# A hybrid attention layer: the window branch's exponentials in pairs of heads, between two of the global branch's, with the maximum subtracted on VectorE

## The chip, the cores and the metric

One Trainium2 chip, eight cores. Each core runs the same program on one of eight sequences (batch 8), with no traffic between the cores. The metric is the device time in microseconds (us) of the slowest core. TensorE's clock has two levels here, 1.2 and 2.4 GHz; the profile gives the granted share of the full one.

## The reference, cut to what matters

```python
h = rms_norm(x, g_pre) * (1 + scale) + shift            # x: 2048 tokens x 1024
qa, ka, va, ga, qb, kb, vb, gb = split(h @ w_in)
# A: global attention, 8 query heads of 64, 2 key/value heads, all 2048 keys
oa = softmax(qa kaT / 8) va * silu(ga)
# B: window attention, 8 query heads, 2 key/value heads, 128 queries against 3 x 128 keys
s = qb kbT / 8 + bias                                    # masked outside +-128
m = maximum(max(s, axis=-1), sink)
e = exp(s - m)
p = e / (sum(e, axis=-1) + exp(sink - m))
ob = p vb * silu(gb)
y = concatenate([oa, ob]) @ w_out
x = x + gate * rms_norm(y, g_post)
```

## The kernel before, in words

The program of each engine is written out by hand, in order; semaphores tie them together. After a first part (normalisation, projections of q, k and v with their rotation) comes the attention loop, and after it the output projection.

The attention loop has 128 steps m (`nM`). One step holds two iterations of A, i = 2m and 2m + 1. An iteration of A is one pair of query heads (hp), 512 queries (qc) and 128 keys (kb). TensorE computes two score tiles of 128 keys x 512 queries (lines 686 and 687) into a pair of PSUM banks, banks 0 and 1 for even i and 2 and 3 for odd i; ScalarE takes the exponential of both in one instruction of 128 x 1024 (line 917); TensorE multiplies the result by V in 16 matmuls a step (line 701), accumulating over 16 kb. The scores of i wait for the exponential of i - 2 (`s_exp`), because that empties their banks.

Eight steps belong to one query block n = m // 8 of B, a step to one of its eight heads, h = m % 8. I call eight such steps a block. TensorE makes the head's scores in bank 7 (line 773); it waits there for VectorE to have read the scores of the head before (`s_ttr`). VectorE adds the bias, takes the minimum of the negated scores and writes them to `s4` (line 1172). ScalarE takes exp(-(s) + nm) with `nm` as its bias, heads 0 and 1 of each four without (line 932) and heads 2 and 3 with a sum of the row (line 934, with a read of the accumulator), and one small exponential for the sinks of four heads (line 938). GpSimd adds up the rows of heads 0 and 1 by halving (`pool_b_fold`, lines 512 and 516); VectorE finishes the sum and takes its reciprocal (`dve_b_den`, lines 1184 to 1190); GpSimd multiplies (`pool_b_norm`, line 523, two instructions for each four heads); VectorE transposes (line 1207), a DMA rearranges, and TensorE multiplies by V much later (`bpv`, line 782).

`work[m]` lists what else is done in step m: half of a projection of 128 features for the gates or for B's queries (four matmuls, line 745; VectorE copies the result out at lines 1139 and 1144, ScalarE takes a tanh at line 924 and VectorE finishes the gate at line 1149), a transpose of A's output (line 711), `bpv`, or the output gate (line 753). In blocks 1 to 12 every odd step but the last of its block has a half projection. At the end of a block VectorE also divides A's output by its sums (`dve_a_norm`, lines 1120 and 1125).

TensorE's order in a step is what the prediction uses most:

```python
            for m in range(nM):
                if m + 1 < nM:
                    pe_a_qk(e, 2 * m + 2)
                    pe_a_qk(e, 2 * m + 3)
                pe_b_qk(e, m // 8, m % 8)
                pe_a_pv(e, 2 * m)
                pe_a_pv(e, 2 * m + 1)
                for k, a, b, part in work[m]:
```

So the scores of iteration 2m + 3 stand in front of all other work of step m, and wait for the exponential of 2m + 1.

## Time and profile before

| what | us |
|---|---|
| median of 3 runs (541.8 to 543.3) | 543.28 |
| the profiled execution | 541.46 |
| its span on the slowest core (core 2) | 539.8 |
| ScalarE busy | 408.1 |
| TensorE (matmul) busy | 443.6 |
| VectorE busy | 341.0 |
| GpSimd busy | 234.4 |

The time that lies around the span is 1.7 us. The attention loop takes the stretch from 133.8 us, A's first exponential, to 466.4 us, its last one; the output projection ends the span. A busy share over the whole span mixes these stages. In rows of the timeline "x2" merges two instructions that follow each other; engine instructions overlap a little, so what counts for a pace is the distance from one start to the next, not the duration.

### The profile page before, as it was taken

The page shows a single profiled execution, that of the slowest core. Times are in us where ns is not written, and L with a number is a line of the kernel's source. Part 1 is how long each engine was busy: PE and PEld are TensorE (multiplying, and loading weights), DVE is VectorE, ACT ScalarE, POOL GpSimd, SP SyncE. Part 2 cuts the span into 40 slices and gives each one's busy share as a digit, 9 for nine tenths or more (in the row PEclk, how much of TensorE's full clock was granted, in tenths as well). Part 3 has the DMA queues.
Part 4 walks back from the last instruction along what each step waited for, and adds up shares of the span by engine and source line. Part 5 has one row for each costly group of instructions (what it writes and reads, how often), then busy time and mean ns, then how long its engine had stood idle before and what let it go on. Part 6 is the DMA issues. An engine that isn't in the chain of part 4 may idle for free.

```text
span 539.8 us, 13329 instructions; the slowest of 8 cores (534.2 to 539.8 us)
## 1 busy us (share of the span) xinstructions
PE 443.6 (82%) x4044; PEld 223.8 (41%) x4102; DVE 341.0 (63%) x745; ACT 408.1 (76%) x674; POOL 234.4 (43%) x267
## 2 busy tenths in 40 slices
PE   0058599998898889889999888899889787889993
PEld 0043355543344444444444444444444344434441
DVE  0086879961266666767666767666776747556775
ACT  1224864454899999999999999999999889634442
POOL 0323598581133654554654553654564447510000
PEclk9998699999889899999999999999999979889998
DMA  8999875429002123124223213324466767657973
GB/s 232 321 341 326 287 169 192 140 69 170 1 2 71 47 82 118 60 61 109 74 76 118 60 60 101 80 79 117 101 159 135 186 129 174 122 155 229 308 244 156
DMA packets 49560, 76.44 MB, mean 142 GB/s; under 512 B 6594, under 2 KB 36050, under 8 KB 48596
## 3 DMA queue, kind: packets, MB, share of 16 engines
q1 hardware_dynamic: 42212, 61.91, 36.4%
q0 software_dynamic: 6304, 13.47, 12.6%
q8 instruction: 36, 0.59, 0.5%
q10 hardware_dynamic: 976, 0.21, 0.2%
q14 instruction: 32, 0.26, 0.2%
HBM read 60.18 MB, written 22.56 MB: 153 GB/s over the span
## 4 chain that ended last, share of the span: by engine, by line
PE 40%; ACT 23%; issue 17%; DMA 7%; DVE 7%; POOL 2%; ACTq 1%; SPq 1%; DVEq 0%; POOLq 0%
ACT big L917 15%; PE psum L799 10%; PE psum L686 7%; PE psum L701 5%; PE psum L745 5%; PE psum L632 5%; DMA big<-onehot 4%; DMA big<-w_v 3%; ACT big L934 3%; PE psum L668 2%; DVE big L1172 2%; ACT big L932 2%; PE psum L773 2%; PE psum L654 1%; DVE big L1072 1%
## 5 line engine op out<-in xcount | busy, mean ns | idle before, releaser
L917 ACT ACTIVATE big<-psum 128x1024 bf16<-128x1024 f32 x256 | 256.8, 1097 | 7.2 <-PE psum L687 7.2
L523 POOL TENSOR_TENSOR big<-big 128x768 bf16<-128x768 f32 (+1 forms) x64 | 89.7, 1424 | 148.8 <-DVE big L1190 148.8
L686 PE MATMUL psum<-big 64*128 64x512 bf16 x256 | 96.8, 387 | 33.8 <-ACT big L917 30.2
L1172 DVE CUSTOM_DVE_ANT_0 big<-psum,big 128x384 f32<-128x384 f32 (+1 forms) x128 | 76.2, 595 | 69.3 <-PE psum L773 69.1
L687 PE MATMUL psum<-big 64*128 64x512 bf16 x256 | 98.9, 395 | 0.0
L701 PE MATMUL psum<-big 128*128 128x65 bf16 x2048 | 88.1, 196 | 1.4 <-ACT big L917 0.6
L701 PEld LDWEIGHTS psum<-big 128*128 128x128 bf16 x2048 | 72.2, 99 | 38.9 <-issue 38.0
L745 PE MATMUL psum<-big 128*128 128x512 bf16 x308 | 84.0, 391 | 2.6 <-issue 0.4
L686 PEld LDWEIGHTS psum<-big 64*128 64x128 bf16 x256 | 23.1, 93 | 116.0 <-issue 115.8
L799 PE MATMUL psum<-big 128*128 128x512 bf16 x250 | 56.9, 386 | 0.6 <-issue 0.3
L516 POOL TENSOR_TENSOR big<-big 128x192 f32<-128x192 f32 (+5 forms) x96 | 40.6, 423 | 14.0 <-POOL big L512 0.4
L934 ACT ACTIVATE big<-big 128x384 f32<-128x384 f32 (+1 forms) x64 | 43.8, 685 | 1.9 <-DVE big L1172 1.9
L932 ACT ACTIVATE big<-big 128x384 f32<-128x384 f32 (+1 forms) x64 | 43.5, 679 | 1.4 <-DVE big L1172 1.4
L860 ACT ACTIVATE big<-psum 128x1024 bf16<-128x1024 f32 x16 | 16.4, 1024 | 36.3 <-PE psum L799 36.3
L773 PE MATMUL psum<-big 64*128 64x384 bf16 (+1 forms) x128 | 41.3, 323 | 1.2 <-DVE big L1172 1.1
L632 PE MATMUL psum<-big 128*128 128x512 bf16 x157 | 37.2, 389 | 2.6 <-DVE big L1080 2.1
L512 POOL TENSOR_TENSOR big<-big 128x384 f32<-128x384 f32 (+1 forms) x32 | 31.0, 969 | 18.5 <-ACT big L932 18.3
L799 PEld LDWEIGHTS psum<-big 128*128 128x128 bf16 x256 | 25.3, 100 | 32.2 <-issue 4.0
L1144 DVE COPY big<-psum 128x512 f32<-128x512 f32 x32 | 22.1, 691 | 26.0 <-PE psum L745 26.0
L745 PEld LDWEIGHTS psum<-big 128*128 128x128 bf16 x352 | 29.1, 100 | 22.1 <-issue 2.4
L1207 DVE STREAM_TRANSPOSE big<-big 128x768 f32<-128x768 f32 (+1 forms) x32 | 29.9, 935 | 2.7 <-POOL big L523 2.7
L1051 DVE SCALAR_TENSOR_TENSOR big<-psum,big 128x1024 f32<-128x1024 f32 x15 | 19.2, 1283 | 15.2 <-ACT big L864 15.2
(117 smaller groups left out, 605.1 us busy)
## 6 DMA issues: line engine op xcount, KB each, us to landing
big<-x SPq DMA_DIRECT2D x28, 512.0 KB, 7.2
bscr<-big SPq DMA_DIRECT2D x28, 384.0 KB, 2.3
big<-bscr SPq DMA_DIRECT2D x112, 96.0 KB, 2.3
big<-w_ada SPq DMA_DIRECT2D x4, 2048.0 KB, 24.0
out<-big SPq DMA_DIRECT2D x15, 512.0 KB, 4.4
big<-w_col POOLq DMA_DIRECT2D x13, 256.0 KB, 6.1
big<-big SPq DMA_DIRECT2D x80, 32.0 KB, 2.9
big<-w_q SPq DMA_DIRECT2D x2, 1024.0 KB, 9.8
```

Of the source, the lines that this page charges most:

```text
L523: e.tensor_tensor(out=P4[hb][:, c0:c1, :, :, t].rearrange("p c g j -> p g c j"), in0=s4[hb].rearrange("p (g t) (c j) -> p t g c j", t=2, c ...
L632: mm = e.matmul(bank(b), Wqkv[:, kc, c0:c0 + 128], hT[:, kc, tsl], start=(kc == 0), stop=(kc == KC - 1))
L686: e.matmul(bank(sL), QKA[lo, 4, ksl], QKA[lo, hp, qsl], start=True, stop=True)
L687: e.matmul(bank(sU), QKA[hi, 4, ksl], QKA[hi, hp, qsl], start=True, stop=True).then_inc(s_qk, 1)
L701: mm = e.matmul(bank(OB[u])[:, 66 * t:66 * t + 65], pt[:, u, 128 * t:128 * t + 128], V66[:, 4 * kb + u, 0:65], start=(kb == 0 and t == 0), ...
L745: mm = e.matmul(bank(6), wslot[slot][:, kc, :], hT[:, kc, nt * 512:(nt + 1) * 512], start=(kc == 0), stop=(kc == KC - 1))
L773: e.matmul(bank(7)[:, 0:128 * (c1 - c0)], QB[parts, j, qsl], KB[parts, ksl], start=True, stop=True).then_inc(s_bqk, 1)
L799: mm = e.matmul(bank(b0 + n), GT[:, ch, tb * 128:(tb + 1) * 128], woslot[SLOT_WO[ch]][:, n * 512:(n + 1) * 512], start=(ch == 0), stop=(ch ...
L917: e.activation(out=PT[i % 4], in_=psum[:, sL:sL + 2, :], func=AF.Exp, scale=0.125).then_inc(s_exp, 1)
L932: e.activation(out=t, in_=t, func=AF.Exp, scale=-1.0, bias=nm[:, 8 * n + h:8 * n + h + 1]).then_inc(s_bex, 1)
L934: e.activation(out=t, in_=t, func=AF.Exp, scale=-1.0, bias=nm[:, 8 * n + h:8 * n + h + 1], accum_out=den[:, 8 * n + h:8 * n + h + 1]).then ...
L1172: e.tensor_tensor_reduce(out=s4[hb][:, h % 4, jsl], in0=bank(7)[:, 0:128 * (c1 - c0)], in1=BT[:, h, jsl], scale=-0.125, scalar=nsink[:, h: ...
```

## The change

The maximum is subtracted on VectorE, one head at a time (`dve_b_sub`, new, line 1193), so ScalarE's exponential of B needs no bias of its own and takes two heads in one instruction. It no longer sums rows. In full blocks the second of the two instructions for four heads takes the four sinks along, which now lie behind the four rows in `s4_sink`. ScalarE issues it only in odd steps, between A's exponentials of 2m and 2m + 1, for the heads of steps m - 3 and m - 2. GpSimd halves the rows of all four heads, twice two heads and then two more levels for four; VectorE sums what is left (16 elements for each 128 keys, for four heads, before 8 for two heads). `dve_b_den` and the second transpose of a block stand one step later.

```diff
@@ act_program
             for m in range(nM + 2):
                 if m < nM:
                     act_a_exp(e, 2 * m)
+                if m >= 3 and m % 2 == 1:
+                    act_b_exp(e, (m - 3) // 8, (m - 3) % 8 // 4, (m - 3) % 4 // 2)
+                if m < nM:
                     act_a_exp(e, 2 * m + 1)
-                if 1 <= m <= nM:
-                    act_b_exp(e, (m - 1) // 8, (m - 1) % 8)
@@ act_b_exp
-            e.wait_ge(s_ttr, 8 * n + h + 1)
-            if h % 4 < 2:
-                e.activation(out=t, in_=t, func=AF.Exp, scale=-1.0, bias=nm[:, 8 * n + h:8 * n + h + 1]).then_inc(s_bex, 1)
-            else:
-                e.activation(out=t, in_=t, func=AF.Exp, scale=-1.0, bias=nm[:, 8 * n + h:8 * n + h + 1], accum_out=den[:, 8 * n + h:8 * n + h + 1]).then_inc(s_bex, 1)
-            if h % 4 == 3:
-                i0 = 8 * n + h - 3
-                e.wait_ge(s_bts, 2 * n + h // 4 + 1)
-                e.activation(out=es[:, i0:i0 + 4], in_=es[:, i0:i0 + 4], func=AF.Exp).then_inc(s_bes, 1)
+            k = 2 * (2 * n + hb) + half
+            heads = s4[hb][:, 2 * half:2 * half + 2, 128 * c0:128 * c1]
+            sinks = s4_sink[hb][:, 1536:1540]
+            e.wait_ge(s_bsub, 2 * k + 2)
+            if half == 1:
+                e.wait_ge(s_bts, 2 * n + hb + 1)
+                if c1 - c0 == 3:
+                    heads = s4_sink[hb][:, 768:1540]
+                else:
+                    e.activation(out=sinks, in_=sinks, func=AF.Exp, scale=-1.0).then_inc(s_bex, 1)
+            e.activation(out=heads, in_=heads, func=AF.Exp, scale=-1.0).then_inc(s_bex, 1)
@@ dve_program
+                if m < nM and m % 2 == 1:
+                    dve_b_sub(e, G, k8 - 1)
+                if 3 <= m < nM + 3 and (m - 3) % 4 == 3:
+                    dve_b_den(e, (m - 3) // 8, ((m - 3) % 8) // 4)
                 if m < nM:
                     dve_b_scores(e, G, k8)
+                if m < nM and m % 2 == 1:
+                    dve_b_sub(e, G, k8)
...
-                if m >= 2 and m - 2 < nM and (m - 2) % 4 == 3:
-                    dve_b_den(e, (m - 2) // 8, ((m - 2) % 8) // 4)
-                if m >= 8 and k8 in (0, 3):
-                    dve_b_tr(e, G - 1, k8 // 3)
+                if m >= 8 and k8 in (0, 4):
+                    dve_b_tr(e, G - 1, k8 // 4)
@@ new function
+        def dve_b_sub(e, n, h):
+            c0, c1 = keys(n)
+            t = s4[h // 4][:, h % 4, 128 * c0:128 * c1]
+            e.wait_ge(s_ttr, 8 * n + h + 1)
+            e.tensor_scalar(out=t, in0=t, scalar1=nm[:, 8 * n + h:8 * n + h + 1], scalar2=None, op0=ALU.subtract).then_inc(s_bsub, 1)
@@ pool_b_fold
-            x, y = s4[hb][:, 0:2, :], fold[hb]
-            e.wait_ge(s_bex, 4 * f + 2)
-            if n >= 1:
-                e.wait_ge(s_btr, 2 * n + hb - 1)
-            e.tensor_tensor(out=y[:, :, 0:w], in0=x[:, :, 128 * c0:128 * c0 + w], in1=x[:, :, 128 * c0 + w:128 * c0 + 2 * w], op=ALU.add).then_inc(s_fold, 1)
-            for k in range(3):
+            x, y = s4[hb], fold[hb]
+            for half in range(2):
+                hs = slice(2 * half, 2 * half + 2)
+                e.wait_ge(s_bex, n_bex(2 * f + half) + 1)
+                if half == 0 and n >= 1:
+                    e.wait_ge(s_btr, 2 * n + hb - 1)
+                e.tensor_tensor(out=y[:, hs, 0:w], in0=x[:, hs, 128 * c0:128 * c0 + w], in1=x[:, hs, 128 * c0 + w:128 * c0 + 2 * w], op=ALU.add).then_inc(s_fold, 1)
+            for k in range(2):
```

TensorE's order and the DMA queues' are as before. On ScalarE, inside block 5, the rows of before begin with A's exponential of iteration 84 (step 42); line 917 is A's exponential, 932 and 934 B's, 938 the sinks', 924 the gates' tanh.

```order
170 L917 ACTIVATE big<-psum 128x1024 x2
171 L932 ACTIVATE big<-big 128x384
172 L917 ACTIVATE big<-psum 128x1024 x2
173 L934 ACTIVATE big<-big 128x384
174 L917 ACTIVATE big<-psum 128x1024 x2
175 L934 ACTIVATE big<-big 128x384
176 L938 ACTIVATE big<-big 128x4
177 L924 ACTIVATE big<-big 128x512
178 L917 ACTIVATE big<-psum 128x1024 x2
179 L932 ACTIVATE big<-big 128x384
```

In the changed kernel A's exponential is line 923, the tanh 930 and B's exponential 944; row 134 begins with iteration 87.

```order
132 L923 ACTIVATE big<-psum 128x1024 x4
133 L944 ACTIVATE big<-big 128x768
134 L923 ACTIVATE big<-psum 128x1024 x3
135 L930 ACTIVATE big<-big 128x512
136 L923 ACTIVATE big<-psum 128x1024
137 L944 ACTIVATE big<-big 128x772
138 L923 ACTIVATE big<-psum 128x1024 x3
```

Before, one exponential of B stood behind each two of A; now one stands in every four of A, inside the pair of an odd step, and nothing of B stands between the pairs.

On VectorE, at the eighth block boundary, before: scores of the last head (1172, with its read), sinks (1177), A's division (1120, 1125), B's output (1200), a gate (1149), then the next block's first scores.

```order
351 L1172 ISA big<-psum,big 128x384
352 L1172 ISA big 128x1
353 L1177 TENSOR_TENSOR big<-big 128x4
354 L1120 RECIPROCAL big<-psum 128x8
355 L1125 TENSOR_TENSOR big<-psum,big 128x4x64 x2
356 L1200 TENSOR_TENSOR big<-psum,big 128x2x128 x2
357 L1149 SCALAR_TENSOR_TENSOR big<-big 128x512
358 L1172 ISA big<-psum,big 128x384
```

The same place in the changed kernel, where 1182 are the scores, 1193 the new subtraction, 1187 the sinks, 1130 and 1135 A's division, 1214 B's output, 1159 the gate, 1143 A's output and 1221 a transpose.

```order
413 L1193 TENSOR_SCALAR big<-big 128x384
414 L1182 ISA big<-psum,big 128x384
415 L1182 ISA big 128x1
416 L1187 TENSOR_TENSOR big<-big 128x4
417 L1193 TENSOR_SCALAR big<-big 128x384
418 L1130 RECIPROCAL big<-psum 128x8
419 L1135 TENSOR_TENSOR big<-psum,big 128x4x64 x2
420 L1214 TENSOR_TENSOR big<-psum,big 128x2x128 x2
421 L1159 SCALAR_TENSOR_TENSOR big<-big 128x512
422 L1182 ISA big<-psum,big 128x384
423 L1182 ISA big 128x1
424 L1143 TENSOR_TENSOR big<-psum,big 128x512
```

Two subtractions came into the odd step, one ahead of its scores and one behind.

## Rows read from the trace of the kernel before

**Rows 1.** Busy time by stretch: us, PE, PEld, DVE, ACT, POOL busy, clock, DMA.

```profile
200.00:240.00 40.00, 35.84 (x396) 18.07 (x402) 27.05 (x72) 40.00 (x65) 19.53 (x23) 1.00 0.27 81
```

**Rows 2.** Timeline of ScalarE, 291 to 299 us: start, us, engine, line.

```profile
291.14 2.02 ACT L917 ACTIVATE big<-psum 128x1024 bf16<-128x1024 f32 x2
292.95 0.72 ACT L932 ACTIVATE big<-big 128x384 f32<-128x384 f32 x1
293.45 2.04 ACT L917 ACTIVATE big<-psum 128x1024 bf16<-128x1024 f32 x2
...
295.76 0.75 ACT L924 ACTIVATE big<-big 128x512 f32<-128x512 f32 x1
296.28 2.06 ACT L917 ACTIVATE big<-psum 128x1024 bf16<-128x1024 f32 x2
298.09 0.75 ACT L934 ACTIVATE big<-big 128x384 f32<-128x384 f32 x1
298.69 2.07 ACT L917 ACTIVATE big<-psum 128x1024 bf16<-128x1024 f32 x2
```

**Rows 3.** Timeline of TensorE for one step, 293.3 to 295.7 us.

```profile
293.31 0.37 PE L686 MATMUL psum<-big 64*128 64x512 bf16 x1 [0.20 <-ACT big L917]
293.52 0.32 PE L773 MATMUL psum<-big 64*128 64x384 bf16 x1
...
295.23 0.39 PE L686 MATMUL psum<-big 64*128 64x512 bf16 x1
```

**Rows 4.** Timelines of TensorE and ScalarE around the first gate product, 415.7 to 419.6 us.

```profile
416.13 0.37 PE L686 MATMUL psum<-big 64*128 64x512 bf16 x1 [0.52 <-ACT big L917]
419.01 0.39 PE L686 MATMUL psum<-big 64*128 64x512 bf16 x1
```

**Rows 5.** ScalarE in the same stretch.

```profile
415.76 0.73 ACT L932 ACTIVATE big<-big 128x384 f32<-128x384 f32 x1
419.56 1.02 ACT L917 ACTIVATE big<-psum 128x1024 bf16<-128x1024 f32 x1 [0.22 <-PE psum L687]
```

**Rows 6.** ScalarE at the first and last boundary of blocks 1 to 12.

```profile
159.53 0.22 ACT L938 ACTIVATE big<-big 128x4 f32<-128x4 f32 x1
159.62 1.95 ACT L917 ACTIVATE big<-psum 128x1024 bf16<-128x1024 f32 x2
...
403.29 0.24 ACT L938 ACTIVATE big<-big 128x4 f32<-128x4 f32 x1
```

**Rows 7.** Group of VectorE's instructions on line 962, 0 to 130 us.

```profile
L962 DVE TENSOR_SCALAR big<-big 128x1024 bf16<-128x1024 f32 x4 | 2.7, 742 | 0.0
```

**Rows 8.** Timelines of GpSimd and VectorE at 290 us, around one small addition.

```profile
289.11 1.00 POOL L512 TENSOR_TENSOR big<-big 128x384 f32<-128x384 f32 x1
...
289.81 0.33 DVE L1177 TENSOR_TENSOR big<-big 128x4 f32<-128x4 f32 x1
```

**Rows 9.** Group of GpSimd's products, 130 to 450 us.

```profile
L523 POOL TENSOR_TENSOR big<-big 128x768 bf16<-128x768 f32 x54 | 78.2, 1470 | 124.5 <-DVE big L1190 124.5
```

**Rows 10.** Busy time by stretch, columns as in rows 1, around a fall of the clock.

```profile
422.00:424.00 2.00, 1.25 (x23) 0.89 (x23) 1.28 (x6) 1.27 (x3) 1.81 (x2) 1.00 0.65 129
434.00:436.00 2.00, 1.78 (x19) 1.31 (x20) 1.53 (x4) 2.00 (x4) 2.00 (x3) 0.50 0.76 181
```

**Rows 11.** ScalarE behind that fall.

```profile
437.61 1.94 ACT L917 ACTIVATE big<-psum 128x1024 bf16<-128x1024 f32 x2 [1.37 <-PE psum L687]
```

**Rows 12.** VectorE at the boundary behind block 7, then behind the loop.

```profile
299.19 0.62 DVE L1172 CUSTOM_DVE_ANT_0 big<-psum,big 128x384 f32<-128x384 f32 x1 [0.67 <-PE psum L773]
...
302.38 0.61 DVE L1172 CUSTOM_DVE_ANT_0 big<-psum,big 128x384 f32<-128x384 f32 x1
...
476.66 1.28 DVE L1051 SCALAR_TENSOR_TENSOR big<-psum,big 128x1024 f32<-128x1024 f32 x1 [1.12 <-ACT big L864]
```

**Rows 13.** TensorE at the same boundary.

```profile
298.49 0.37 PE L686 MATMUL psum<-big 64*128 64x512 bf16 x1 [0.51 <-ACT big L917]
...
300.34 0.39 PE L686 MATMUL psum<-big 64*128 64x512 bf16 x1
```

More of the change, by code:

```diff
@@ L118, in build_program @@
         o_A = region(4096)
-        o_B = region(7680)
+        o_B = region(7688)
         o_SM = region(1024)
@@ L176, in build_program @@
         den = f32v(small(128), 128)
-        es = f32v(small(128), 128)
         ones_f = ropec[:, 0:128]
@@ L330, in build_program, with n_bex @@
         order6 = {job: k for k, job in enumerate(in_bank6)}
+        def n_bex(k):
+            return k + sum(k > i for i in (1, 3, 61, 63)) + (k in (1, 3, 61, 63))
         def keys(n):
@@ L1176, in dve_b_scores @@
                 e.wait_ge(s_ttr, 8 * n + h + 1)
-                e.tensor_tensor(out=es[:, i0:i0 + 4], in0=nm[:, i0:i0 + 4], in1=sinkb[:, h - 3:h + 1], op=ALU.add).then_inc(s_bts, 1)
+                e.tensor_tensor(out=s4_sink[hb][:, 1536:1540], in0=nsink[:, h - 3:h + 1], in1=nm[:, i0:i0 + 4], op=ALU.subtract).then_inc(s_bts, 1)
+        def dve_b_sub(e, n, h):
[3 more added lines that the diff above has]
+            e.tensor_scalar(out=t, in0=t, scalar1=nm[:, 8 * n + h:8 * n + h + 1], scalar2=None, op0=ALU.subtract).then_inc(s_bsub, 1)
         def dve_b_den(e, n, hb):
@@ L1183, in dve_b_den @@
             e.wait_ge(s_fold, 4 * k + 4)
-            e.tensor_reduce(out=den[:, i0:i0 + 2], in_=fold[hb][:, :, 0:8 * (c1 - c0)], axis=AX.X, op=ALU.add).then_inc(s_bsum, 1)
+            e.tensor_reduce(out=den[:, i0:i0 + 4], in_=fold[hb][:, :, 0:16 * (c1 - c0)], axis=AX.X, op=ALU.add).then_inc(s_bsum, 1)
             e.wait_ge(s_bsum, k + 1)
-            e.wait_ge(s_bex, 4 * k + 4)
-            e.wait_ge(s_bes, k + 1)
-            e.tensor_tensor(out=den[:, i0:i0 + 4], in0=den[:, i0:i0 + 4], in1=es[:, i0:i0 + 4], op=ALU.add).then_inc(s_bden, 1)
+            e.tensor_tensor(out=den[:, i0:i0 + 4], in0=den[:, i0:i0 + 4], in1=s4_sink[hb][:, 1536:1540], op=ALU.add).then_inc(s_bden, 1)
             e.wait_ge(s_bden, k + 1)
```

23 lines of the change are left out of this document (11 added, 12 removed).

## The prediction

> **What bounds the kernel now.** I read the busy times by stretch first. In the middle of the attention loop ScalarE is busy for the whole of each 40 us, TensorE for 36 of them, VectorE for 27 and GpSimd for 19.5, at full clock [rows 1]. So ScalarE sets the pace, and the whole question is how far behind it the next limit lies. TensorE's 36 of 40 doesn't say: its record is of busy time, and what matters is a loop of waits between the two engines.
>
> ScalarE's timeline gives its own pace [rows 2]. Two exponentials of A take 1.81 us from their start to the next instruction (291.14 to 292.95), 0.905 each. One of B takes 0.50 for heads 0 and 1 (292.95 to 293.45), 0.60 with the sum for heads 2 and 3 (298.09 to 298.69), a tanh 0.52. The small one of the sinks takes 0.09 [rows 6]. From the boundary behind block 0 to that behind block 12 are 243.76 us [rows 6], 20.31 a block, 5.08 for two steps.
>
> The loop of waits is in TensorE's timeline [rows 3]. Scores of the odd iteration of a step start at 293.31, released by A's exponential that started at 292.95 - 0.905 = 292.045: 1.27 us from its start. Behind them come B's scores, the products with V and four matmuls of a projection, and the next scores, which the step after the next pair needs, start at 295.23, 1.92 later. How soon ScalarE can start on such scores is seen where it waited for them: TensorE started them at 419.01, ScalarE at 419.56, 0.55 later [rows 4, 5]. Add them: from the start of exponential 2m + 1 to that of 2m + 4 at least 1.27 + 1.92 + 0.55 = 3.74 us. The place of rows 4 and 5 is a check: there the step has eight matmuls of the gate instead of four, the scores stand 2.88 behind their release, and the exponential starts 4.70 behind exponential 2m + 1 (415.76 - 0.905), as 1.28 + 2.88 + 0.55 would have it.
>
> Before, ScalarE itself needs 0.905 + 0.50 + 1.81 + 0.50 = 3.72 for the same way, or 3.9 with sums and more with a tanh. The loop of waits lies level with ScalarE's own work, just covered by B's exponentials, of which two stand in each such way.
>
> **The change on ScalarE.** A block loses four of B's exponentials at 0.50, four at 0.60 and two small ones at 0.09, 4.6 us, and gets four of two heads. No row shows one of 768 elements. The nearest: 384 elements 0.50, 512 elements (tanh) 0.52, 1024 elements from PSUM 0.905. A line from 384 to 1024 gives 0.74, one from 512 gives 0.71; I take 0.72, bounds 0.52 and 0.905. The Trainium skill (ScalarE: Activation LUTs, Rules for kernel authors) budgets about 0.3 us an instruction and 0.83 ns an element, so an estimate from it is 0.94 us for 768; the starts in the rows stand closer than that budget. By it the sum below would grow by another 0.9 us a block. ScalarE's own need falls by 4.6 - 2.9 = 1.7 us a block.
>
> **The loop of waits after.** TensorE's order is the same. Call a the start of the second exponential of an odd step. Behind it come, without anything of B, the two of the even step (a + 0.905, a + 1.81) and the first of the next odd step, which ScalarE could start at a + 2.715 (with a tanh at a + 3.24). Its scores stand behind the step's work on TensorE, which begins only when exponential a is done, so it starts at a + 3.74: ScalarE waits. Then come its 0.905 and B's 0.72, and only then the next a. Period of two steps: 3.74 + 0.905 + 0.72 = 5.36 us, where before there were 5.08. B's exponential now lies inside the loop that binds instead of covering it: TensorE stands idle for its 0.72, since all work of the step stands behind the scores that the second exponential releases. The even steps hold no such wait: from a + 1.81 to the first exponential of the step after next are 0.905 + 2.65 and more.
>
> A block of the middle has three such periods with a projection in the odd step and one with the product by V of B, where scores follow 1.85 behind the release instead of 1.92 [rows 13]: 5.29: 3 x 5.36 + 5.29 = 21.37 against 20.31, +1.06 a block, +12.7 us for blocks 1 to 12. In block 0, with smaller exponentials of B and a low clock in two places, nearly the same sum stands on both sides: +0.5. In blocks 13 to 15 several odd steps have no projection, and there the loop is shorter, but the two gate products make it longer; before, TensorE and VectorE already held ScalarE up there. I take 0, bounds -3 and +3.
>
> **VectorE.** Eight subtractions of 384 elements a block. The nearest row is a like instruction of 1024 elements into bf16, 0.742 [rows 7]; in proportion 384 take 0.28, and the whole 0.742 is the upper bound. With something fixed in it I take 0.37: 3.0 us a block (2.2 to 5.9), with waits of each for its scores and a longer sum some 3.7. VectorE goes from 13.7 us in a block of 20.3 (27.05 of 40) to 17.4 of 21.4. No wait of TensorE for VectorE follows from that alone: the subtraction of an odd step stands behind the scores that release TensorE. The tight place is the boundary of blocks. Before, VectorE starts the last head's scores 0.70 behind the release of that step (298.49 to 299.19) and the next block's first scores, with sinks, A's division, B's output and the gate between them, 3.19 later [rows 12, 13]. Now a subtraction of 0.37 and its wait of 0.1 come in between, and with 0.61 for the scores themselves they end at 0.70 + 3.19 + 0.47 + 0.61 = 4.97. TensorE wants them one period and 0.21 behind that release, at 5.5 (the 0.21 from [rows 3]).
>
> **GpSimd** gets 1.00 + 1.00 + 1.00 and about 0.6 (half the elements) for the rows of four heads where it had a chain that halves from 1.00 down, with 2 x 1.47 for the products [rows 8, 9]: 6.6 us in a half block of 10.7. Its sum is ready about 2 us behind the release of the fourth head's later step, when VectorE comes to it; the products are then done, by my count, about 1 us ahead of the scores that overwrite them. Nothing for the sum, nothing above 0.5 a block at its upper end.
>
> VectorE and GpSimd do hold each other up: an addition of four elements, started at 289.81 while GpSimd ran one of 1.00 us from 289.11, took 0.33 and ended as that one did [rows 8]. If subtractions meet this too, half of them, for 0.3 to 0.7 each, make 1 to 3 us a block on VectorE, and the 0.5 at the boundary is gone. The Trainium skill (SBUF — State Buffer, Who interferes with whom) says that a VectorE instruction with two SBUF inputs, or a tensor_scalar in a two-port mode, shares a port pair with GpSimd and that the later one waits for the whole of the other. By that rule all eight subtractions can be held up, by the rows only the instructions with two tensor inputs are sure to be. For this I put +2 us into the sum (an average of 0.17 a block), bounds 0 and +25.
>
> **Behind the loop.** The first output waits for ScalarE, not for B's last block: it starts at 476.66 on a release by ScalarE [rows 12]. VectorE still has A's division, B's output and a gate to do ahead of B's last sum, over 3 us by rows 12, and GpSimd's longer fold, some 2 us, lies beside them. Nothing, at most 1 us.
>
> **Sum.** 12.7 + 0.5 + 0 + 2 = +15.2 on the profiled execution's 541.46, 556.7. The median of the runs lies 1.8 above that execution, so 558.
>
> **Rivals.**
> - *ScalarE's saving is paid out.* For it speak its 40 of 40. It then gives 1.7 a block, 27 us over 16: 516. It decides if the way from release to next scores is 1.6 us or less, or if scores could be started while B's exponential runs; against it rows 3, 4 and 5, and the order of TensorE. Part of it (TensorE catching up somewhere I don't see) would end near 535. Chance 0.11.
> - *No change.* The period needs 0.28 less, for example B's exponential at 0.45. Below the bound I gave. 0.05.
> - *VectorE sets the pace.* Held up by GpSimd at most subtractions, its scores come late at the boundary and at the sums, and TensorE waits at line 773. At 0.6 us in three steps a block over 14 blocks that is 25 us: about 580. For it speaks the addition of rows 8, and 17.4 us plus 3 in 21.4; against it that a longer period gives VectorE room too. It decides from about 0.5 us of hold-up at a boundary. 0.17.
> - *The clock falls more often.* Behind a stretch with TensorE busy for 1.25 of 2 us at full clock there is one at the 1.2 GHz level [rows 10], and ScalarE then waited 1.37 us [rows 11]. TensorE will be idle for about 1 us in each 5.36, more than in the middle now. Ten such falls would add 14 us, giving 572. Against it: in the middle TensorE waits at the end of a block for 0.51 [rows 13] at full clock [rows 1], and after the change it still works for 2 x (1.92 + 0.21) = 4.3 us in each period. 0.12. The Trainium skill (TensorE: Matmul & The Clock Gate, Part 1) says that activity releases the throttle and idleness brings it back; by that rule this rival is the direction to expect.
>
> **How the numbers follow.** The forecast has 0.55, with its own range 550 to 568. A change of less than 0.3%, 1.6 us, is about what a measurement of this kernel can't tell from none. The range for eight in ten goes from 546 to 578: it leaves out the faster cases, no change, and the ends of the two slow rivals. Faster 0.11, same 0.05, slower 0.84.
>
> **What the profile after would show.** ScalarE below its full share in the middle of the loop, some 36 of 40, with waits for lines 686 and 687 of some 0.5 to 1 us in odd steps at its first exponential of A; TensorE's waits for A's exponential larger, ahead of the second scores of odd steps, about 1 us; B's exponential of two heads at a pace of 0.71 to 0.74; a block of 21.4 us. If TensorE waits at line 773 for VectorE, the third rival holds; if ScalarE stays at 40 of 40 and a block takes 18.6, the first. A pace of 0.9 for B's exponential, or long subtractions, would make the time larger than forecast.

## The result

The changed kernel takes 572.04 us (median; 571.0 to 572.8) against 543.29 us in the same rounds: 1.0533 of it, interval 1.0506 to 1.0561. That is 28.8 us more where 15 were forecast. The time lies inside the range given for eight in ten (546 to 578) and outside the narrower one of the forecast itself (550 to 568): one term of the sum was far too small and another too large, and the runs below separate them. In some executions the cores of one die show a lower granted clock and take longer; the ratios leave these out, and the medians of five of the experiments hold one to three of them, which moves them by at most 1 us.

The head of the profile after, of its slowest core, number 6:

```profile
span 570.0 us, 13301 instructions; the slowest of 8 cores (564.1 to 570.0 us)
PE 439.9 (77%) x4044; PEld 219.1 (38%) x4102; DVE 428.1 (75%) x873; ACT 390.6 (69%) x518; POOL 283.2 (50%) x267
```

Busy time by stretch, columns as in [rows 1]:

```profile
240.00:280.00 40.00, 31.27 (x351) 15.20 (x357) 36.34 (x85) 34.73 (x41) 24.83 (x24) 1.00 0.29 77
```

ScalarE had 40.00 of 40 in [rows 1] and now has 34.7; TensorE fell from 35.8 to 31.3 (32.8 in the very stretch of [rows 1]) at full clock. VectorE rose from 27 to 36.3, which was forecast at some 32.5 (17.4 of 21.4). What the engines wait for now, in the sums over the program (us, times, longest):

```profile
ACT big L923 <- PE psum L692: 52.0, 77, 2.5
PE psum L691 <- ACT big L923: 41.1, 56, 1.3
PE psum L706 <- DVE big L1135: 16.0, 15, 1.8
```

ScalarE and TensorE wait for each other, and at the product of A with V (line 706) TensorE waits for VectorE once a block (line 1135 is A's division, which frees that PSUM bank).

**Inside a block.** ScalarE's timeline, to compare with [rows 2]; 923 is A's exponential, 944 B's, 930 the tanh:

```profile
305.44 2.84 ACT L923 ACTIVATE big<-psum 128x1024 bf16<-128x1024 f32 x3
308.15 0.65 ACT L930 ACTIVATE big<-big 128x512 f32<-128x512 f32 x1
309.07 1.02 ACT L923 ACTIVATE big<-psum 128x1024 bf16<-128x1024 f32 x1 [0.27 <-PE psum L692]
309.99 0.83 ACT L944 ACTIVATE big<-big 128x768 f32<-128x768 f32 x1
310.73 2.84 ACT L923 ACTIVATE big<-psum 128x1024 bf16<-128x1024 f32 x3
```

And TensorE's scores there, as in [rows 3]:

```profile
306.60 0.37 PE L691 MATMUL psum<-big 64*128 64x512 bf16 x1 [0.82 <-ACT big L923]
308.53 0.39 PE L691 MATMUL psum<-big 64*128 64x512 bf16 x1
```

The second exponential of an odd step starts at 305.44, TensorE's step 1.16 later, the next scores 1.93 after that, ScalarE's first exponential of the next odd step 0.54 after those. Then 0.92 for it and 0.74 for B's: 5.29 us from 305.44 to 310.73. Forecast: 1.27 + 1.92 + 0.55 + 0.905 + 0.72 = 5.36.

**At the block boundary** something else happens. VectorE, then GpSimd, then TensorE:

```profile
270.03 1.23 DVE L1193 TENSOR_SCALAR big<-big 128x384 f32<-128x384 f32 x1
271.19 0.19 DVE L1130 RECIPROCAL big<-psum 128x8 f32<-128x8 f32 x1
271.55 0.76 DVE L1135 TENSOR_TENSOR big<-psum,big 128x256 f32<-128x256 f32 x2 [0.17 <-DVE big L1130]
```

```profile
270.05 0.99 POOL L517 TENSOR_TENSOR big<-big 128x384 f32<-128x384 f32 x1
```

```profile
272.12 0.86 PE L706 MATMUL psum<-big 128*128 128x65 bf16 x16 [1.21 <-DVE big L1135]
```

The last subtraction of the block (1193) starts together with GpSimd's folding addition and lasts 1.23 us, until 0.2 behind its end. A's division stands behind it, and TensorE waits 1.21 us for the division. The same effect shows over all 128 subtractions (ns: shortest, median, longest):

```profile
L1193 DVE TENSOR_SCALAR big<-big x128: 304/421/1768, 139.9 to 496.2; 128x384 f32<-128x384 f32 x112, 128x256 f32<-128x256 f32 x16
```

Half of them need the 0.42 that was about forecast (0.37), but the group's mean is 0.713: 91.3 us in all, where 0.37 would make 47.

**The clock.** In the stretch above it is full, but in blocks 1 to 12 of this core it falls three times to the 1.2 GHz level, each time just behind the end of a block. Block 10 had such a fall on core 6 and none on core 4, so the two show what one costs (the first row of either is the whole block, columns as in [rows 1], the clock third from the end; the second row of core 6 is the fall itself):

```profile
359.20:382.58 23.38, 18.90 (x199) 9.14 (x202) 18.86 (x46) 18.63 (x21) 13.38 (x12) 0.93 0.28 78
361.60:365.00 3.40, 3.18 (x25) 1.52 (x25) 3.29 (x9) 1.94 (x2) 1.59 (x2) 0.50 0.10 38
```

```profile
359.52:381.71 22.19, 17.97 (x202) 8.65 (x202) 19.19 (x46) 18.62 (x22) 13.38 (x12) 1.00 0.28 83
```

The block with the fall is 1.19 us longer; blocks 5 and 6, which also have cores of either kind, give 1.25 and 1.19. Before, there is no such fall in blocks 1 to 12 on seven of the eight cores, and one on core 2.

**Where the 30.4 us between the two profiled executions lie.** The marks are ScalarE's instructions on B's last heads of blocks: of the changed kernel

```profile
162.18 0.62 ACT L944 ACTIVATE big<-big 128x512 f32<-128x512 f32 x1
...
427.45 0.85 ACT L944 ACTIVATE big<-big 128x772 f32<-128x772 f32 x1 [0.31 <-DVE big L1193]
...
497.32 0.61 ACT L944 ACTIVATE big<-big 128x512 f32<-128x512 f32 x1
```

and of the kernel before, on the same core 6 (span 539.6 us; [rows 6] has core 2):

```profile
161.17 0.26 ACT L938 ACTIVATE big<-big 128x4 f32<-128x4 f32 x1
...
470.27 0.21 ACT L938 ACTIVATE big<-big 128x4 f32<-128x4 f32 x1
```

Before, blocks 1 to 12 took 243.3 us (20.27 each; the mark between stands at 404.47), now 265.27 (22.11 each): +22.0. By the comparison above an estimated 3.6 of these are the three falls of the clock. Up to the first mark +1.0, blocks 13 to 15 65.8 to 69.87, +4.1, behind the last mark 69.33 to 72.68, +3.3. How the last two share their sum differs by core: over all eight cores the means are +5.9 and +0.7.

### The profile page after: what moved, and what is told of

It reads as the page before. It is cut to its first block, busy times and chain, and to the rows that moved or that the text cites. A ratio compares the mean times of both kernels' runs of the same rounds, so it can differ in the third digit from the quotient of the medians.

```text
span 570.0 us, 13301 instructions; the slowest of 8 cores (564.1 to 570.0 us)
## 1 busy us (share of the span) xinstructions
PE 439.9 (77%) x4044; PEld 219.1 (38%) x4102; DVE 428.1 (75%) x873; ACT 390.6 (69%) x518; POOL 283.2 (50%) x267
## 4 chain that ended last, share of the span: by engine, by line
PE 42%; issue 15%; DVE 14%; ACT 14%; DMA 8%; POOL 4%; SPq 1%; DVEq 1%; ACTq 0%; POOLq 0%
PE psum L804 10%; ACT big L923 8%; PE psum L750 8%; PE psum L706 7%; PE psum L691 7%; DMA big<-x 4%; ACT big L944 4%; DVE big L1193 4%; DMA big<-w_v 3%; DVE big L1182 3%; PE psum L637 3%; PE psum L673 2%; PE psum L778 2%; POOL big L493 2%; PE psum L716 1%
## 5 line engine op out<-in xcount | busy, mean ns | idle before, releaser
L923 ACT ACTIVATE big<-psum 128x1024 bf16<-128x1024 f32 x256 | 249.8, 1024 | 52.0 <-PE psum L692 52.0
L528 POOL TENSOR_TENSOR big<-big 128x768 bf16<-128x768 f32 (+1 forms) x64 | 91.8, 1457 | 75.5 <-DVE big L1204 75.5
L691 PE MATMUL psum<-big 64*128 64x512 bf16 x256 | 89.3, 394 | 42.3 <-ACT big L923 41.1
L706 PE MATMUL psum<-big 128*128 128x65 bf16 x2048 | 90.0, 196 | 17.4 <-DVE big L1135 16.0
L517 POOL TENSOR_TENSOR big<-big 128x384 f32<-128x384 f32 (+1 forms) x64 | 64.7, 1013 | 74.8 <-ACT big L944 74.6
L1182 DVE CUSTOM_DVE_ANT_0 big<-psum,big 128x384 f32<-128x384 f32 (+1 forms) x128 | 76.1, 595 | 31.3 <-PE psum L778 30.5
L706 PEld LDWEIGHTS psum<-big 128*128 128x128 bf16 x2048 | 73.3, 99 | 59.0 <-issue 56.6
L1193 DVE TENSOR_SCALAR big<-big 128x384 f32<-128x384 f32 (+1 forms) x128 | 91.3, 713 | 4.3
L692 PE MATMUL psum<-big 64*128 64x512 bf16 x256 | 90.2, 397 | 0.0
L750 PE MATMUL psum<-big 128*128 128x512 bf16 x308 | 83.7, 390 | 3.2 <-issue 0.9
L691 PEld LDWEIGHTS psum<-big 64*128 64x128 bf16 x256 | 19.1, 94 | 108.8 <-issue 108.1
L804 PE MATMUL psum<-big 128*128 128x512 bf16 x250 | 58.2, 392 | 2.0 <-DVE big L1214 1.5
L521 POOL TENSOR_TENSOR big<-big 128x384 f32<-128x384 f32 (+1 forms) x64 | 52.9, 826 | 9.2
L944 ACT ACTIVATE big<-big 128x768 f32<-128x768 f32 (+1 forms) x64 | 51.9, 811 | 1.5 <-DVE big L1193 1.5
L866 ACT ACTIVATE big<-psum 128x1024 bf16<-128x1024 f32 x16 | 16.4, 1024 | 37.1 <-PE psum L804 37.1
L637 PE MATMUL psum<-big 128*128 128x512 bf16 x157 | 38.3, 397 | 2.4 <-DVE big L1090 2.1
L804 PEld LDWEIGHTS psum<-big 128*128 128x128 bf16 x256 | 25.6, 101 | 34.0 <-issue 6.5
L750 PEld LDWEIGHTS psum<-big 128*128 128x128 bf16 x352 | 29.3, 100 | 22.6 <-issue 2.9
```

The lines of the kernel that those rows point to most:

```text
L517: e.tensor_tensor(out=y[:, hs, 0:w], in0=x[:, hs, 128 * c0:128 * c0 + w], in1=x[:, hs, 128 * c0 + w:128 * c0 + 2 * w], op=ALU.add).then_in ...
L528: e.tensor_tensor(out=P4[hb][:, c0:c1, :, :, t].rearrange("p c g j -> p g c j"), in0=s4[hb].rearrange("p (g t) (c j) -> p t g c j", t=2, c ...
L637: mm = e.matmul(bank(b), Wqkv[:, kc, c0:c0 + 128], hT[:, kc, tsl], start=(kc == 0), stop=(kc == KC - 1))
L691: e.matmul(bank(sL), QKA[lo, 4, ksl], QKA[lo, hp, qsl], start=True, stop=True)
L692: e.matmul(bank(sU), QKA[hi, 4, ksl], QKA[hi, hp, qsl], start=True, stop=True).then_inc(s_qk, 1)
L706: mm = e.matmul(bank(OB[u])[:, 66 * t:66 * t + 65], pt[:, u, 128 * t:128 * t + 128], V66[:, 4 * kb + u, 0:65], start=(kb == 0 and t == 0), ...
```

## The experiments

Twelve kernels; the ratio is to the kernel before in the same rounds. Differences of two medians in the text come from different rounds, in which the kernel before had 541.8 to 543.3, so they are good to about 1 us.

| kernel | us | ratio, 95% interval |
|---|---|---|
| after | 572.04 | 1.0533, 1.0506 to 1.0561 |
| b_behind | 566.21 | 1.0426, 1.0407 to 1.0445 |
| norm_first | 564.63 | 1.0405, 1.0390 to 1.0421 |
| two_inside | 573.04 | 1.0558, 1.0530 to 1.0586 |
| shared_inside | 563.91 | 1.0378, 1.0352 to 1.0403 |
| shared_behind | 537.67 | 0.9910, 0.9882 to 0.9939 |
| before_inside | 622.11 | 1.1493, 1.1454 to 1.1532 |
| before_inside_old | 552.51 | 1.0190, 1.0163 to 1.0218 |
| behind_norm_first | 553.51 | 1.0207, 1.0178 to 1.0236 |
| shared_tuned | 530.23 | 0.9773, 0.9745 to 0.9801 |
| shared_even | 582.64 | 1.0753, 1.0726 to 1.0780 |
| light_fold | 553.64 | 1.0193, 1.0163 to 1.0223 |
| light_fold_behind | 540.16 | 0.9940, 0.9917 to 0.9963 |

### B's exponential behind the pair (b_behind)

```diff
                     act_a_exp(e, 2 * m)
+                    act_a_exp(e, 2 * m + 1)
                 if m >= 3 and m % 2 == 1:
                     act_b_exp(...)
-                if m < nM:
-                    act_a_exp(e, 2 * m + 1)
```

> The changed kernel with only the place of B's exponential moved: behind both of A's exponentials of an odd step instead of between them. Loop of waits between ScalarE and TensorE: B's 0.73 us leaves the loop, two steps need 3.74 + 0.905 = 4.65 us instead of 5.3, a block could come to 18.6 us, and the time to about 523 us if nothing else stood in the way. VectorE as a second limit: it is busy for about 19.7 us of a block of 22.1 now, so a block can't fall below about 20, and the time ends at 541 to 550 us, with TensorE waiting for VectorE at B's scores in most blocks. If VectorE alone had set the pace of the changed kernel (no loop), moving an exponential of ScalarE changes nothing: 570 us. I expect about 545 us.

Measured 566.21 us, far above the 545 I had named: only 5.8 come back, so the loop alone is not the explanation. Its period inside a block did fall, from 5.29 to 4.87, but the boundary grew, on TensorE, then ScalarE:

```profile
296.44 1.15 PE L706 MATMUL psum<-big 128*128 128x65 bf16 x16 [1.81 <-DVE big L1134]
```

```profile
299.33 1.94 ACT L922 ACTIVATE big<-psum 128x1024 bf16<-128x1024 f32 x2 [2.48 <-PE psum L692]
```

TensorE waits 1.81 us for A's division and ScalarE then 2.48 for scores; a block takes 22.09. Between the two waits the clock is at its lower level:

```profile
296.20:299.40 3.20, 2.96 (x25) 1.88 (x25) 3.11 (x8) 0.72 (x2) 2.25 (x2) 0.50 0.00 0
```

On this core it falls eight times in blocks 1 to 12, on six of the others five times. The same block with a fall on one core and without on another differs by 0.8 us (block 5: 23.14 and 22.34) to 1.5 us (block 10: 21.54 and 20.03). So what the loop gives up is taken by VectorE's lateness and, for an estimated 0.7 us a block of this core, by the clock. My statement of the cause fell here.

### A's division ahead of the last subtraction (norm_first)

```diff
-                if m < nM and m % 2 == 1:
-                    dve_b_sub(e, G, k8)
                 if m < nM and k8 == 7:
                     dve_a_norm(e, G)
+                if m < nM and m % 2 == 1:
+                    dve_b_sub(e, G, k8)
```

> The changed kernel with only one order changed on VectorE: at the end of a block A's division stands ahead of the last subtraction instead of behind it. Loop of waits alone: no change, 572 us. Hold-up of VectorE by GpSimd at the boundary of blocks (a subtraction that takes 1.23 us instead of 0.4 stands ahead of A's division, for which TensorE waits): the boundary's period falls from 6.4 to 5.4 or so in most blocks, 0.6 to 1 us a block, and the time to 558 to 565 us. VectorE's load as the limit everywhere: its load is the same, so 572 us.

Measured 564.63, 7.4 less than the changed kernel, with the same instructions and B's exponential still inside. The place of this division costs that much, with the subtraction in front of it held up and with what comes of the wait: the clock falls once in blocks 1 to 12 of the profiled core, not three times. A block takes 21.52, and in blocks 1 to 10 periods up to 5.6 are left (6.1 in block 11 and 6.5 in block 12, where the fall is), so hold-ups elsewhere remain.

### Two instructions of one head, inside (two_inside)

```diff
+                e.activation(out=heads[:, 0, :], in_=heads[:, 0, :], func=AF.Exp, scale=-1.0)
+                e.activation(out=heads[:, 1, :], in_=heads[:, 1, :], func=AF.Exp, scale=-1.0).then_inc(s_bex, 1)
```

(likewise for the heads with the sinks)

> The changed kernel with each exponential of two heads made of two instructions of one head, at the same place between A's two. Loop of waits: B's time lies in the loop with a slope of one; two instructions of 0.47 to 0.50 us for one of 0.73 add 0.21 to 0.27 us to each of 63 periods, 13 to 17 us, 585 to 589 us. VectorE sets the pace: ScalarE has room and the longer period gives VectorE room, so less than 6 us, 572 to 578.

Measured 573.04 only. ScalarE's timeline says why:

```profile
256.75 0.51 ACT L948 ACTIVATE big<-big 128x384 f32<-128x384 f32 x1
257.16 0.51 ACT L949 ACTIVATE big<-big 128x384 f32<-128x384 f32 x1
257.57 2.84 ACT L923 ACTIVATE big<-psum 128x1024 bf16<-128x1024 f32 x3
```

Without a bias, one head has a pace of 0.41, not the 0.50 of [rows 2], so the edit adds 0.82 - 0.735 = 0.09 to the loop, not the 0.21 or more that I had counted. The periods went from 5.29 to 5.38: in the trace what is put inside the pair is paid in full. The time says less: its interval overlaps that of the changed kernel, and the 572 to 578 that I had named for VectorE as the limit hold it as well. So this run agrees with the loop and doesn't show it.

### No subtractions, one maximum for two heads (shared_inside, shared_behind)

Both heads of an instruction subtract the greater of their two maxima, which VectorE's scores of the second head leave, and ScalarE takes it as bias. Softmax is the same by it, since it doesn't depend on what is subtracted.

```diff
+            i = 8 * n + 4 * hb + 2 * half + 1
+            e.wait_ge(s_ttr, i + 1)
...
+            e.activation(out=heads, in_=heads, func=AF.Exp, scale=-1.0, bias=nm[:, i:i + 1]).then_inc(s_bex, 1)
...
+                                   scalar=nsink2[:, h:h + 1] if h % 2 == 0 else nm[:, 8 * n + h - 1:8 * n + h], ...)
```

shared_behind has also the order of b_behind.

> The changed kernel without VectorE's subtractions: the two heads of a pair share one maximum (the second head's minimum starts from the first one's result), which goes into the exponential of two heads as its bias; same place between A's two, GpSimd folds all rows as in the changed kernel. Loop of waits: the period stays near 5.3 to 5.35 us, a block 21.2 to 21.4, so the share of the loop in the loss is what remains over the kernel before: 555 to 560 us. VectorE as the main cause: its load goes back to 14 to 15 us a block, and the time to 543 or less, down to 520 if ScalarE's saving is then paid out.

> No subtractions (a shared maximum of two heads as bias) and B's exponential of two heads behind both of A's exponentials of an odd step. Loop of waits: two steps need 3.74 + 0.905 = 4.65 us, ScalarE 4 x 0.905 + 0.74 + some tanh and sinks = 4.7, VectorE some 15 us a block and out of the way: a block of 18.8 instead of 20.3, with 16 blocks about 20 to 24 us below the kernel before, 520 to 526 us. If VectorE or GpSimd hold-ups were independent of the subtractions, or the place of B's exponential didn't matter, it would be no faster than the version with B's exponential inside.

Measured 563.91 and 537.67. Here VectorE has no subtractions, and the place inside the pair costs 26.2 us by itself, more than the 5.8 with them (and B's exponential with a bias is longer, 0.83; the sinks have 0.09 of their own). Its periods are 5.37 to 5.49 and nothing is left of the boundary's wait. The other way round: with the place behind, the subtractions cost 566.2 - 537.7 = 28.5 (the falls of the clock in b_behind with them; shared_behind has none on six cores and one on two); inside, 8.1. Either of the two steps alone makes most of the loss, 3.8 and 4.3% where both make 5.3, and they don't add: the slower of two limits counts. shared_behind was expected at 520 to 526 and came out at 537.67, with TensorE still waiting for VectorE's order; shared_tuned below takes that up.

### The kernel before, with its one-head exponentials inside (before_inside, before_inside_old)

```diff
                     act_a_exp(e, 2 * m)
-                    act_a_exp(e, 2 * m + 1)
                 if 1 <= m <= nM:
                     act_b_exp(e, (m - 1) // 8, (m - 1) % 8)
+                if m < nM:
+                    act_a_exp(e, 2 * m + 1)
```

> The kernel before with only the place of B's exponential of one head moved: between A's two exponentials of every step. No subtraction, no other work for GpSimd. Loop of waits: two steps need 3.74 + 0.905 + 0.50 to 0.60 = 5.15 to 5.25 us instead of 5.08, so +0.3 to +0.7 us a block, 548 to 555 us. ScalarE as the only limit: its work is the same, so 543 us.

Measured 622.11, far outside. ScalarE's timeline:

```profile
305.96 0.61 ACT L933 ACTIVATE big<-big 128x384 f32<-128x384 f32 x1 [0.70 <-DVE big L1173]
```

The head of step m - 1 is not ready that early: its scores on VectorE end within step m, and the wait for them now lies inside the loop. The run tested lateness, not the place. The second version, before_inside_old, takes the head of step m - 2:

```diff
+                if m >= 2:
+                    act_b_exp(e, (m - 2) // 8, (m - 2) % 8)
```

> The kernel before with B's exponential of one head between A's two of every step, now for the head of two steps before instead of one, whose scores are long done. Loop of waits: 3.74 + 0.905 + 0.50 to 0.60, 5.15 to 5.25 us for two steps instead of 5.08: 546 to 552 us. The 622 us of the version with the head of one step before then came from ScalarE waiting for VectorE's scores of that head. If the place between the pair costs more than that, 560 us or above.

Measured 552.51, +10.7 with a block of 20.95, 5.24 for two steps. The forecast's loop for this order is 3.74 + 0.905 + 0.50 to 0.60 = 5.15 to 5.25: it holds in a kernel without a single subtraction, and on none of its cores does the clock fall in blocks 1 to 12. The instructions are those of before; only the place differs, and all that follows B's exponential comes one step later.

### Both orders mended (behind_norm_first)

b_behind and norm_first together.

> The changed kernel with both reorderings: B's exponential of two heads behind both of A's, and A's division ahead of the last subtraction. Loop of waits plus hold-up at the boundary: periods of 4.87 and a boundary of 5.2 to 5.5 instead of 7.3 to 8.4, a block of 20.0 to 20.4, 542 to 548 us. VectorE's load as the limit (about 19.7 us a block with its hold-ups): the periods grow to 5.0 or more and it stays above 550 us.

Measured 553.51: the two give 18.5 us together and 5.8 and 7.4 alone. It is still 2.1% slower than before, and VectorE is at 35.9 of 40:

```profile
280.00:320.00 40.00, 35.81 (x396) 17.49 (x395) 35.90 (x89) 36.98 (x44) 25.27 (x24) 1.00 0.25 81
```

I had expected more (542 to 548); a limit was left that neither order touches. A part of it is a plain wait of VectorE for GpSimd's last addition, at B's sums, which the changed kernel has once, for 0.7 us (us, times, longest):

```profile
DVE big L1199 <- POOL big L521: 8.6, 13, 1.5
```

### A different order around the shared maximum (shared_tuned, shared_even)

shared_tuned puts A's division ahead of the sinks' subtraction and B's sums behind the scores in shared_behind. shared_even then moves B's exponential to even steps:

```diff
-                if m >= 3 and m % 2 == 1:
-                    act_b_exp(e, (m - 3) // 8, (m - 3) % 8 // 4, (m - 3) % 4 // 2)
+                if m >= 2 and m % 2 == 0:
+                    act_b_exp(e, (m - 2) // 8, (m - 2) % 8 // 4, (m - 2) % 4 // 2)
```

> The version with a shared maximum and B's exponential behind both of A's, with VectorE's order changed in two places: the sum of four heads (for which VectorE waited 1.0 and 1.6 us for GpSimd with B's next scores queued behind it) stands behind the scores of its step, and at the end of a block A's division stands ahead of the sinks (which took 1.06 us while GpSimd held them up). Loop of waits: periods fall from 4.7 to 5.3 us to 4.65 to 4.9, a block from 20.0 to about 19.0, 14 to 16 us less than before the reordering, 522 to 528 us. If ScalarE's own work is the limit (18.8 us a block) the same. If VectorE's order was not what held TensorE, 537 us as without it.

> As shared_tuned, and B's exponential of two heads stands behind A's pair of even steps, one step sooner after its scores. Loop of waits: B covers the way between the pairs in the same manner, 4.65 to 4.8 us for two steps, GpSimd's sums are ready a step sooner, so 520 to 528 us, the same as shared_tuned or up to 4 us less. If a tanh, which also stands in even steps, crowds ScalarE there, TensorE's odd steps wait instead and it is 3 to 6 us slower than shared_tuned.

shared_tuned: 530.23 us, 2.3% less than the kernel before, the fastest here. A block takes 19.53, and ScalarE is full again:

```profile
280.00:320.00 40.00, 37.06 (x424) 18.64 (x424) 29.16 (x76) 39.80 (x51) 27.03 (x25) 1.00 0.25 81
```

So the whole of it pays, two heads in one instruction without sums of rows on ScalarE, when the maximum costs VectorE nothing and the instruction stands where it delays nobody. How much of the gain is VectorE's new order alone isn't shown: no run gives the kernel before that order. shared_even: 582.64 where 520 to 528 were expected, a miss. ScalarE's small exponential of the sinks waits for VectorE, 35.9 us in 30 waits. The subtraction of four elements that it waits for stands behind A's division at the end of a block, and is itself held up by GpSimd's addition, which started at 297.91:

```profile
299.01 0.21 ACT L941 ACTIVATE big<-big 128x4 f32<-128x4 f32 x1 [1.70 <-DVE big L1191]
```

```profile
297.99 0.93 DVE L1191 TENSOR_TENSOR big<-big 128x4 f32<-128x4 f32 x1
```

Over all 32 of them the shortest took 0.15 us, the median one 1.05, the longest 1.43.

The mean granted clock in blocks 1 to 12 is 0.94 here, with nine or ten falls on every core, so a part of the miss is the clock's.

### GpSimd's additions made short (light_fold, light_fold_behind)

What was still open: is VectorE late by its own instructions or by GpSimd's?

```diff
+            v = 16 * (c1 - c0)
...
-                e.tensor_tensor(out=y[:, hs, 0:w], in0=x[:, hs, 128 * c0:128 * c0 + w], in1=x[:, hs, 128 * c0 + w:128 * c0 + 2 * w], ...)
+                e.tensor_tensor(out=y[:, hs, 0:v], in0=x[:, hs, 128 * c0:128 * c0 + v], in1=x[:, hs, 128 * c0 + w:128 * c0 + w + v], ...)
...
-                e.tensor_tensor(out=y[:, :, 0:w], in0=y[:, :, 0:w], in1=y[:, :, w:2 * w], ...)
+                e.tensor_tensor(out=y[:, :, 0:v], in0=y[:, :, 0:v], in1=y[:, :, 0:v], ...)
```

light_fold is the changed kernel with it, light_fold_behind is behind_norm_first with it. Both leave most of B's elements out of the sums; the number of instructions and all waits are the same.

> The changed kernel, with GpSimd's folding additions over 16 elements for each 128 keys only, where the levels had 64, 32 and 16: 96 elements a partition in each of the two first additions and 192 in the two behind, for 384, 384, 384 and 192 before. The number of instructions and all waits stay; B's sums leave most of their rows out. GpSimd's two products stay. If it is GpSimd's additions that hold VectorE's subtractions up, the mean of line 1193 falls from 0.71 us to 0.5 or less, the wait at the block boundary goes away as it did with A's division first, and the time is 562 to 566. The periods inside a block stay at 5.2 to 5.3, since that loop has no GpSimd in it. If the boundary is late only by VectorE's own longer list of work, or by the products, the time stays at 570 to 573.

> The same short additions of GpSimd in the kernel with B's exponential behind the pair and A's division ahead of the last subtraction (553.5 us). There neither the loop nor the division binds, and VectorE is busy for 36 of 40 us. If VectorE's busy time is to a large part time in which GpSimd holds it up, a block falls from 21.0 to about 20.1 us and the time is 538 to 544, within 1 percent of the kernel before. If the eight subtractions cost VectorE that by themselves, or by the products, the time stays at 550 to 554.

light_fold: 553.64 us, 18.4 less than the changed kernel, where I had given it 6 to 10. Nothing on VectorE, TensorE or ScalarE was edited. B's exponentials in ScalarE's timeline of it (line 945):

```profile
161.23 0.62 ACT L945 ACTIVATE big<-big 128x512 f32<-128x512 f32 x1
...
291.91 0.84 ACT L945 ACTIVATE big<-big 128x768 f32<-128x768 f32 x1
297.22 0.84 ACT L945 ACTIVATE big<-big 128x772 f32<-128x772 f32 x1
302.51 0.83 ACT L945 ACTIVATE big<-big 128x768 f32<-128x768 f32 x1
307.71 0.84 ACT L945 ACTIVATE big<-big 128x772 f32<-128x772 f32 x1
...
413.17 0.84 ACT L945 ACTIVATE big<-big 128x772 f32<-128x772 f32 x1
```

Periods of 5.31, 5.29 and 5.20 with no boundary to be seen: from 161.23 to 413.17 12 blocks take 251.94 us, 21.00 each. That is the loop of waits alone, and the clock is full throughout, on all eight cores; so the run takes away both VectorE's lateness and the falls of the clock. shared_inside, whose VectorE has no subtractions and whose GpSimd has its full additions, gives nearly the same: 21.55 a block, of which 4 x 0.09 for the bias and 2 x 0.09 for the sinks are its own, so 21.01 without them. The subtractions' mean fell, but not to the 0.5 that I had named:

```profile
L1194 DVE TENSOR_SCALAR big<-big 128x384 f32<-128x384 f32 (+1 forms) x128 | 67.3, 525 | 4.5 <-issue 0.3
```

What is left comes from the products, 13 of the 14 us by which the held-up subtractions exceed 0.42. VectorE, then GpSimd in the same kernel:

```profile
272.25 1.70 DVE L1194 TENSOR_SCALAR big<-big 128x384 f32<-128x384 f32 x1
...
274.59 0.16 DVE L1188 TENSOR_TENSOR big<-big 128x4 f32<-128x4 f32 x1
```

```profile
270.85 2.89 POOL L529 TENSOR_TENSOR big<-big 128x768 bf16<-128x768 f32 x2 [2.69 <-DVE big L1205]
```

The subtraction that meets the second product ends 0.2 behind it; it is early in the step and TensorE doesn't need it. At the boundary the sinks' addition has 0.16 and the subtraction (at 274.70) 0.42. light_fold_behind: 540.16 us, inside the 538 to 544 expected and 0.6% under the kernel before. The eight subtractions as such cost little; beside GpSimd's full folds the same orders need 553.51. These 13 us aren't hold-ups alone: the wait at B's sums, 8.6 us there, is 0.7 us in one place here.

## Why the prediction was right in direction and off in its terms

- **The loop of waits: the mechanism right, the term too large.** Its parts were forecast at 1.27, 1.92, 0.55, 0.905 and 0.72 and measured at 1.16, 1.93, 0.54, 0.92 and 0.74. The release comes 0.11 sooner here than in [rows 3], and the period with B's product is 5.20. A block of the loop alone is 21.00 (light_fold) where 21.37 stood in the forecast: 8.6 us over blocks 1 to 12, not 12.7. That it binds is shown by before_inside_old and by shared_inside against shared_behind; two_inside agrees.
- **"For this I put +2 us into the sum": this step failed.** The changed kernel needs 22.11 a block and light_fold 21.00, which makes 13.3 us in blocks 1 to 12, an estimated 9.7 of them by VectorE's lateness and 3.6 by the three falls of the clock; over the whole run shorter additions gave back 18.4. The bounds of 0 to 25 held it, the value did not. The reasoning behind the value took half of the subtractions as held up for 0.3 to 0.7 and then averaged it over all blocks as if slack would take most of it. But one of them comes at the tight place itself: TensorE waits for line 1135 in 15 blocks, 16.0 us together. The forecast had even named 0.5 us as the point from which this decides. In [rows 8] the addition started 0.70 into GpSimd's instruction and waited for the rest; one that starts with it waits for 1.0, which the value taken left out. The Trainium skill (SBUF — State Buffer, Who interferes with whom) has the later of two such instructions wait for the whole of the other. The trace agrees: 1.23 us for an instruction of 0.42 beside one of 0.99 on GpSimd, and 1.70 beside a product of 1.44.
- **Where the wait shows: missed.** It was looked for at line 773, at B's scores. TensorE waits at 706 for A's division. I had put the new subtraction ahead of the next scores in the sum, and had overlooked that the division, too, stands behind it and frees a bank that TensorE needs earlier. norm_first puts a price on it: 7.4 us.
- **VectorE's share.** Forecast 17.4 us of a block, without hold-ups; measured 19.3 (231.48 over blocks 1 to 12). In light_fold it is 17.2 (206.32 over the same):

```profile
162.18:427.45 265.27, 215.61 (x2376) 105.61 (x2412) 231.48 (x535) 230.87 (x268) 163.38 (x150) 0.98 0.29 77
```

```profile
161.23:413.17 251.94, 213.06 (x2416) 104.65 (x2416) 206.32 (x538) 229.81 (x267) 117.06 (x150) 1.00 0.30 80
```

  So the size of its own work was about right, and 2.1 us a block are hold-ups by GpSimd's additions.
- **ScalarE's numbers.** B's two heads have a pace of 0.74 (309.99 to 310.73), forecast 0.72. Busy share 34.7 of 40, forecast 36; light_fold, without the boundary's wait, has 36.5 (229.81 of 251.94). The budget of the Trainium skill (ScalarE: Activation LUTs, Rules for kernel authors) gave an estimate of 0.94; it is for an instruction whose bias is a pointer operand, and this one has none. The trace has 0.74 without a bias and, in shared_behind, 0.83 with one, both below the budget.
- **Blocks 13 to 15 and behind the loop.** Forecast 0 and at most 1, measured +4.1 and +3.3 on core 6 and, as means of the eight cores, +5.9 and +0.7. In light_fold these means are +2.6 and +0.5, so a part is again the additions. Behind the loop the last sinks wait 1.18 us for the subtraction (ScalarE's line 943 at 497.21). The rest isn't separated by a run. The clock is one candidate: core 6 has a mean granted clock of 0.961 after and 0.974 before, which by the spans is 2 x (0.039 x 570 - 0.026 x 539.6) = 16 us more at the level of 1.2 GHz, 10 of them in blocks 1 to 12. No run here changes the clock alone.
- **The rivals.** The saving paid out and no change: neither. VectorE sets the pace: this one is true beside the loop, since each of the two alone costs most of the loss (shared_behind against b_behind and against shared_inside). The clock falls more often: true too, but not the main cause. It gave 572 us with ten falls of 1.4 us, and that the time is 572 is luck: in blocks 1 to 12 there are three falls, and one costs about 1.2 where a core without it can be compared. The kernels without the wait at the boundary, light_fold and the kernel before, have none or one there, which speaks for the falls coming of those waits; that isn't shown. [Rows 10] don't bear the reading that the prediction gives them: the fall comes at 432.6 us, 8.6 behind the stretch in which TensorE was busy for 1.25 of 2.

That the time lies near the forecast at all is in part luck: errors of 12.7 for 8.6 and 2 for 13.3 partly cancel; without the too large loop the forecast would have been 554 and farther off.

## What to carry to other kernels

An instruction moved between two that feed another engine is paid in full if the two engines form a loop of waits, even where it used to be hidden; look at which release it stands ahead of. When work moves to VectorE while GpSimd is half busy, cost each instruction at its own time plus that of the GpSimd instruction which the same event starts, and ask what stands behind it at the tightest boundary. Read the granted clock over the whole loop and on every core, not in one stretch, before a wait is given its price. When a mend gives little, try the other suspect too before giving up the theory: with two limits close together each mend shows only the distance to the next (5.8 and 7.4 alone, 18.5 together).

## What the runs showed of the hardware

- A bias taken from a row of maxima costs ScalarE about 0.09 us an instruction: one head 0.41 without (256.75 to 257.16) and 0.50 with it [rows 2]; two heads 0.74 without and 0.83 with it:

```profile
288.87 0.94 ACT L942 ACTIVATE big<-big 128x768 f32<-128x768 f32 x1
289.70 3.86 ACT L923 ACTIVATE big<-psum 128x1024 bf16<-128x1024 f32 x4
```

  (shared_behind). Of what the exponentials of a block cost less, without the sums, two thirds come from the bias and one third from fewer instructions: 8 x 0.50 = 4.0, 8 x 0.41 = 3.3, 4 x 0.74 = 3.0.
- The size of an instruction says little of its time beside GpSimd: an addition or subtraction of four elements took up to 1.43 us in shared_even (median 1.05) and 0.16 in light_fold.
- A fall of the granted clock from 1.00 to 0.50 made a block of the changed kernel 1.2 us longer (block 10: 23.38 us on core 6, 22.19 on core 4), and 0.8 to 1.5 in b_behind.
